# A fused hybrid layer on eight cores: K's third block begun in the ramp, x in halves, the index query rotated before the norm

## The edit

- The units are redealt: unit 3 is K's fourth k half (was unit 6), the query's units are 4, 5, 6, 8, V's are 7, 9, 10, 11. K's last two units are laid out block by block, so the first 256 columns of unit 2 (`EARLY`) are K's third block for k = 0 and 1. They are loaded, rounded and split by themselves.
- TensorE multiplies K's third block for k = 0 after x's first tile and for k = 1 after the second; x's tiles 1 and 2 are rounded and split in halves, tile 1 is also loaded in halves.
- The index query leaves PSUM without the norm, is rotated and transposed; the norm (squared) goes into the weights `wI`. The transposes of the norm and the logits are dealt out between half jobs of K's third and fourth block.
- GpSimd takes over the second copy of the query's rounded part, the small products of the norm, and half of the index key's rest. The index key's rounded part moves from GpSimd to ScalarE.
- V's first unit, the query's last and two more of V are loaded ahead of the gathers of K's rotated rows; ScalarE rounds units 7, 8 and 9 within the search.

```diff
-K_UNITS = (0, 1, 2, 6)
+K_UNITS = (0, 1, 2, 3)
-Q_UNITS = (3, 4, 5, 7)
-V_UNITS = tuple(range(8, 12))
+Q_UNITS = (4, 5, 6, 8)
+V_UNITS = (7, 9, 10, 11)
-PLACES = (0, 1, 2, 3, 4, 0, 1, 3, 2, 4, 0, 3)
+PLACES = (0, 1, 2, 3, 4, 0, 1, 2, 4, 0, 1, 3)
+HALVES = 3
+EARLY = slice(0, 2 * P)
-TASKS = {3: ["P"], 7: ["R4", "R5"], 8: ["R6", "R7"], 10: ["B"], 17: ["Q", "V0"], ...
+TASKS = {2: ["H7"], 3: ["H8"], 4: ["R4", "R5"], 5: ["H9"], 7: ["R6", "R7"], 9: ["P"], 12: ["B"], 18: ["Q", "V0"], ...
 # loads (SyncE)
-                sp.dma_start(first_b[:], t_in["first_b"]).then_inc(first_loaded[1], 16)
+                sp.dma_start(first_b[:, X_B], t_in["first_b"][:, X_B]).then_inc(first_loaded[1], 16)
+                sp.dma_start(unit_raw(K_UNITS[2])[:, EARLY], t_in["units"][K_UNITS[2]][:, EARLY]).then_inc(early_loaded, 16)
+                sp.dma_start(first_b[:, X_B.stop:], t_in["first_b"][:, X_B.stop:]).then_inc(first_loaded[2], 16)
...
+                load_unit(3)
                 for t in range(4, TILES):
                     load_rows(t)
                 sp.wait_ge(S["ki_sum"], 2)
...
-                load_unit(3)
...
+                for n in (7, 8, 9, 10):
+                    load_unit(n)
                 gather_k(0)
                 gather_k(1)
-                load_unit(8)
-                load_unit(7)
-                load_unit(9)
-                load_unit(10)
 # GpSimd
+            pool.wait_ge(S["w_lo"], 4)
+            pool.wait_ge(S["qi_hi"], 1)
+            g.tensor_scalar(qiH[HD:P, :, :], qiH[0:HD, :, :].bitcast(F32), 1.0, None, ALU.mult).then_inc(S["qi_hi"], 1)
+            halo = rstd[:, TILES - 2:TILES - 1]
+            pool.wait_ge(S["qi_hi"], 2)
+            pool.wait_ge(S["rstd_ready"], 1)
+            g.tensor_scalar(wI[:], w_raw[:], own, own, ALU.mult, ALU.mult).then_inc(S["wI_ready"], 1)
...
+            pool.wait_ge(S["ki_hi"], 2)
+            g.tensor_tensor(kiH[HD:P, HALF:SEQ], kk[0:HD, HALF:SEQ], kiH[0:HD, HALF:SEQ].bitcast(F32), ALU.subtract).then_inc(S["ki_rest"], 1)
 # TensorE
+            k_second(0, 2)
+            for k in range(1, HALVES):
...
+                if k == 1:
+                    k_second(1, 2)
...
-            for k in range(3):
-                k_second(k, 2)
-            norm_rows()
-            k_second(3, 2)
-            pe.wait_ge(S["rbc_ready"], 2)
+            k_second(2, 2)
+            k_second(3, 2, (0,))
             pe.wait_ge(S["iq_rope"], 6)
             for h in range(IH):
                 i = nc.tensor.transpose(pb[2][:, h * P:(h + 1) * P], iq[:, h * HD:h * HD + P], ident[:])
             i.then_inc(S["qiT_psum"], 1)
-            k_second(0, 3)
-            k_second(1, 3)
-            pe.wait_ge(S["ki_lo"], 2)
+            k_second(3, 2, (1,))
+            k_second(4, 2)
+            k_second(5, 2, (0,))
+            norm_rows(0)
+            k_second(5, 2, (1,))
+            norm_rows(1)
+            k_second(6, 2, (0,))
+            pe.wait_ge(S["ki_lo"], 1)
             pe.wait_ge(S["qi_hi"], 2)
             pe.wait_ge(S["qi_lo"], 2)
+            logits(0)
+            k_second(6, 2, (1,))
+            k_second(7, 2, (0,))
+            pe.wait_ge(S["ki_rest"], 1)
+            for j in (1, 2):
+                pe.wait_ge(S["k_raw"], j)
+                logits(j)
+            logits(3)
+            k_second(7, 2, (1,))
+            logits(4)
+            k_second(0, 3, (0,))
+            logits(5)
+            logits(6)
+            k_second(0, 3, (1,))
+            logits(7)
+            for k in (1, 2, 3):
+                k_second(k, 3)
+            pe.wait_ge(S["rbc_ready"], 2)
             for j in range(3):
...
+                own_unit(Q_BLOCK, j, 7)
             for k in range(4, KB):
...
+                k_second(k, 3)
 # ScalarE
+            round_unit(3)
             square_rows(4)
-            for t in range(5, TILES):
-                square_rows(t)
+            act.wait_ge(S["iq_psum"], 1)
+            A(iq[:, 0:IH * HD], pb[2][:, 0:IH * HD], ACT.Copy)
+            A(w_raw[:], pb[2][:, IH * HD:IQC], ACT.Copy).then_inc(S["iq_ready"], 1)
+            for t in (5, 6):
+                square_rows(t)
+            act.wait_ge(S["qiT_psum"], 1)
+            A(qiH[0:HD, :, :].rearrange("p h s -> p (h s)"), pb[2][0:HD, :], ACT.Copy).then_inc(S["qi_hi"], 1)
+            square_rows(7)
...
-            A(iq[:, 0:IH * HD], pb[2][:, 0:IH * HD], ACT.Copy, scale=own)
-            A(wI[:], pb[2][:, IH * HD:IQC], ACT.Copy, scale=own).then_inc(S["iq_ready"], 1)
...
-            for n in (7, 8, 9):
+            relu(0)
+            round_unit(4)
+            for j in range(1, len(LOGITS)):
+                relu(j)
+            for n in (5, 6):
                 round_unit(n)
```

More of the change, by code:

```diff
@@ L135 @@
 K_BANK = (3, 5, 0, 3)
+KI_BANK = (2, 7)
 CONV_BANK = {H_BLOCK: 0, C_BLOCK: 4}
@@ L287, in build @@
         row_loaded = [sem(f"row_loaded{t}") for t in range(TILES)]
-        first_loaded = [sem(f"first_loaded{n}") for n in range(2)]
+        first_loaded = [sem(f"first_loaded{n}") for n in range(3)]
         x_loaded = [sem(f"x_loaded{k}") for k in range(KB)]
+        x1_loaded = [sem(f"x1_loaded{n}") for n in range(2)]
         ki_w_loaded = sem("ki_w_loaded")
+        early_loaded = sem("early_loaded")
         iq_w_loaded = [sem(f"iq_w_loaded{a}") for a in range(2)]
@@ L308, in k_bank, with ki_bank, k_columns @@
             return pb[K_BANK[b] + n]
+        def ki_bank(n):
+            return pb[KI_BANK[n]]
+        def k_columns(unit, cb, kk_):
+            at = P * (4 * (cb - 2) + kk_ if unit in K_UNITS[2:] else 2 * kk_ + cb)
+            return slice(at, at + P)
         def ki_part(a):
@@ L338, in released @@
             if n in V_UNITS:
-                return (S["v_unit"], n - V_UNITS[0] + 1) if n < V_UNITS[-1] else (S["v_psum"], TILES)
+                return (S["v_unit"], V_UNITS.index(n) + 1) if n < V_UNITS[-1] else (S["v_psum"], TILES)
             if n in OUT_UNITS:
@@ L371, in unit_is_hi @@
             if n in V_UNITS:
-                return S["v_w_hi"], n - V_UNITS[0] + 1
+                return S["v_w_hi"], V_UNITS.index(n) + 1
             return S["w_hi"], sum(1 for m in range(n + 1) if m not in WHOLE_UNITS + V_UNITS)
@@ L411, in load_x @@
             def load_x(k):
+                if k == 1:
+                    for n in range(2):
+                        cols = slice(n * HALF, (n + 1) * HALF)
+                        sp.dma_start(xraw[:, k, cols], t_in["xT"][k][:, cols]).then_inc(x1_loaded[n], 16)
+                    return
                 sp.dma_start(xraw[:, k, :], t_in["xT"][k]).then_inc(x_loaded[k], 16)
@@ L432, in _ @@
                     sp.dma_start(iqraw[:, 4 * a:4 * a + 4, :], t_in["w_iq"][:, 4 * a:4 * a + 4, :]).then_inc(iq_w_loaded[a], 16)
-                load_unit(2)
+                sp.dma_start(unit_raw(2)[:, EARLY.stop:], t_in["units"][2][:, EARLY.stop:]).then_inc(unit_loaded[2], 16)
                 for a, table in enumerate((rotC, rotS)):
@@ L539, in split_k @@
                 g.tensor_tensor(KL[:, b, :], Kf[:, b, :], KH[:, b, :].bitcast(F32), ALU.subtract).then_inc(S["k_lo"], 1)
-            n = K_UNITS[2]
+            a, b = SECOND_PARTS
             pool.wait_ge(S["k2_hi"], 1)
[L543 to L553, removed]
+            g.tensor_tensor(unit_lo(2)[:, a], unit_raw(2)[:, a], unit_hi(2)[:, a].bitcast(F32), ALU.subtract).then_inc(S["k2_lo"], 1)
+            pool.wait_ge(*unit_is_hi(2))
+            g.tensor_tensor(unit_lo(2)[:, b], unit_raw(2)[:, b], unit_hi(2)[:, b].bitcast(F32), ALU.subtract).then_inc(S["w_lo"], 1)
+            split_unit(3)
+            pool.wait_ge(S["w_lo"], 4)
[5 more added lines that the diff above has]
+            g.tensor_scalar(wI[:], w_raw[:], own, own, ALU.mult, ALU.mult).then_inc(S["wI_ready"], 1)
+            g.tensor_scalar(half_rstd[:], own, 0.5, None, ALU.mult)
+            g.tensor_scalar(half_rstd2[:], own, 0.5, own, ALU.mult, ALU.mult)
+            g.tensor_scalar(r2_diag[:, HALO:OWN], ident[:], own, own, ALU.mult, ALU.mult).then_inc(S["r2_built"], 1)
+            g.tensor_scalar(r2_diag[:, 0:HALO], ident[:, P - HALO:P], halo, halo, ALU.mult, ALU.mult).then_inc(S["r2_built"], 1)
+            pool.wait_ge(S["r2_built"], 2)
+            pool.wait_ge(S["ki_hi"], 2)
+            g.tensor_tensor(kiH[HD:P, HALF:SEQ], kk[0:HD, HALF:SEQ], kiH[0:HD, HALF:SEQ].bitcast(F32), ALU.subtract).then_inc(S["ki_rest"], 1)
+            pool.wait_ge(S["ki_rest"], 1)
+            for n in range(4, 10):
                 split_unit(n)
@@ L598, in k_job @@
             def k_job(cb, n, k, unit, kk_):
-                wh = unit_hi(unit).rearrange("p (k c) -> p k c", k=4)[:, kk_, (cb % 2) * P:(cb % 2 + 1) * P]
-                wl = unit_lo(unit).rearrange("p (k c) -> p k c", k=4)[:, kk_, (cb % 2) * P:(cb % 2 + 1) * P]
+                wh, wl = unit_hi(unit)[:, k_columns(unit, cb, kk_)], unit_lo(unit)[:, k_columns(unit, cb, kk_)]
                 cols = slice(n * HALF, (n + 1) * HALF)
@@ L608, in _, with k_second @@
```

(130 more changed lines are left out.)

68 lines of the change are left out of this document (16 added, 52 removed).

## The program it belongs to

```python
xn = rms_norm(x, norm_pre_g)                     # x: 1024 x 1024 float32
proj = einsum("bsd,dp->bsp", xn, w_in)
h, b_gate, c_gate, z_conv, q, k, v, z_attn, q_idx, k_idx, w_idx = split(proj)
y_conv = b_gate * conv3_causal(c_gate * h) * silu(z_conv)
q, k, q_idx, k_idx = (rope_partial(a, pos, 16) for a in (q, k, q_idx, k_idx))
score = einsum("bqh,bqhs->bqs", w_idx / 2, relu(q_idx . k_idx / 8))   # 4 index heads of 64
sel = top_k(where(admissible, score, -inf), 256)
o = softmax(q . k[sel] / 8) . v[sel]             # 8 heads of 64
y = concat(y_conv, o * silu(z_attn)) @ w_out
x = x + rms_norm(y, norm_post_g)
```

## The kernel as it stood

| | |
|---|---|
| time, median of 2 runs | 191.78 us (191.63 to 191.94) |
| profiled execution, its own time | 192.06 us |
| its span on the slowest core | 190.1 us |
| span of the cores | 188.8 to 190.1 us |
| granted TensorE clock, the cores' means | 0.992 to 0.999 |
| busy: TensorE / VectorE / ScalarE / GpSimd | 96% / 69% / 65% / 63% |
| chain that ended last: TensorE / SyncE's queue / DMA | 68% / 12% / 9% |
| HBM read and written | 34.39 MB and 0.52 MB |

### Profiler output for the unedited kernel

The page is one execution under the profiler, slowest core; times in us unless marked ns, Lnnn a source line. Parts: engine busy times, 40 slices in busy tenths (PEclk is TensorE's granted clock), DMA queues, the critical chain, the costliest instruction groups (busy, mean ns, idle before and its releaser), DMA issues.

```text
span 190.1 us, 2851 instructions; the slowest of 8 cores (188.8 to 190.1 us)
## 1 busy us (share of the span) xinstructions
PE 181.9 (96%) x968; PEld 150.4 (79%) x968; DVE 131.7 (69%) x334; ACT 122.7 (65%) x218; POOL 120.2 (63%) x67
## 2 busy tenths in 40 slices
PE   6999999998999999999999999999999999999990
PEld 6858888885677888888888888999678767889970
DVE  0554710729995757998689999989767576977444
ACT  2676664886794476445566668693578888968460
POOL 1025000503759599694950599998899999977910
PEclk9999999999999999999999999999999999999997
DMA  6999999979846784964416539973576646477002
GB/s 140 304 321 296 328 292 302 342 205 252 248 64 209 206 219 81 309 127 72 190 26 104 208 94 330 312 244 128 196 246 221 226 129 211 143 236 278 0 0 110
DMA packets 13438, 37.78 MB, mean 199 GB/s; under 512 B 2144, under 2 KB 4320, under 8 KB 13424
## 3 DMA queue, kind: packets, MB, share of 16 engines
q1 hardware_dynamic: 13280, 37.34, 65.5%
q10 hardware_dynamic: 144, 0.26, 0.4%
HBM read 34.39 MB, written 0.52 MB: 184 GB/s over the span
## 4 chain that ended last, share of the span: by engine, by line
PE 68%; SPq 12%; DMA 9%; POOL 3%; DVE 2%; ACT 2%; issue 2%; DVEq 0%; ACTq 0%
PE banks L594 15%; PE banks L596 15%; PE banks L595 15%; DMA rows<-x_rows 9%; PE banks L688 8%; SPq L417 4%; PE banks L866 4%; PE banks L851 4%; PE banks L840 3%; POOL wlo L516 3%; SPq L412 2%; PE banks L677 2%; SPq L432 2%; SPq L435 1%; PE banks L724 1%
## 5 line engine op out<-in xcount | busy, mean ns | idle before, releaser
L516 POOL TENSOR_TENSOR wlo<-wraw,whi 128x1024 fp32r<-128x1024 f32 x25 | 59.3, 2398 | 12.5 <-ACT whi L909 10.2
L909 ACT ACTIVATE whi<-wraw 128x1024 fp32r<-128x1024 f32 x23 | 23.9, 1054 | 9.5 <-DMA wraw<-units 9.5
L594 PE MATMUL banks<-whi,xh 128*128 128x512 f32 x72 | 28.2, 392 | 0.0
L596 PE MATMUL banks<-whi,xl 128*128 128x512 f32 x72 | 28.0, 390 | 0.0
L595 PE MATMUL banks<-wlo,xh 128*128 128x512 f32 x72 | 28.0, 389 | 0.0
L594 PE MATMUL banks<-xh,whi 128*128 128x512 f32 x60 | 23.7, 395 | 0.1
L595 PE MATMUL banks<-xl,whi 128*128 128x512 f32 x60 | 23.4, 390 | 0.0
L596 PE MATMUL banks<-xh,wlo 128*128 128x512 f32 x60 | 23.4, 390 | 0.0
L1007 ACT ACTIVATE junk_high<-key,cand 128x512 bf16<-128x512 int16 x16 | 11.5, 721 | 10.3 <-DVE cand L1251 10.3
L1007 ACT ACTIVATE junk_low<-key,cand 128x512 bf16<-128x512 f32 x16 | 11.6, 723 | 9.2 <-DVE cand L1251 7.7
L537 POOL TENSOR_SCALAR KH<-Kf 128x1024 fp32r<-128x1024 f32 x4 | 11.1, 2778 | 9.2 <-DMA Kf<-rotG 9.2
(11 more groups left out here) (225 smaller groups left out, 455.2 us busy)
## 6 DMA issues: line engine op xcount, KB each, us to landing
wraw<-units SPq DMA_DIRECT2D x30, 512.0 KB, 4.7
rows<-x_rows SPq DMA_DIRECT2D x8, 512.0 KB, 17.2
xraw<-xT SPq DMA_DIRECT2D x7, 512.0 KB, 11.7
more_raw<-units SPq DMA_DIRECT2D x5, 512.0 KB, 4.7
whi_raw<-units SPq DMA_DIRECT2D x4, 512.0 KB, 5.9
iqraw<-w_iq SPq DMA_DIRECT2D x2, 520.0 KB, 21.6
adm<-admit SPq DMA_DIRECT2D x2, 512.0 KB, 5.7
xg<-own_T SPq DMA_DIRECT2D x1, 520.0 KB, 6.8
```

The costliest lines, as they stand in the source:

```text
L516: g.tensor_tensor(unit_lo(n), unit_raw(n), unit_hi(n).bitcast(F32), ALU.subtract).then_inc(S["w_lo"], 1)
L594: mm(acc, lh, rh, start=first, stop=False)
L596: return mm(acc, ll, rh, start=False, stop=last)
L909: A(unit_hi(n), unit_raw(n), ACT.Copy).then_inc(S["v_w_hi"] if n in V_UNITS else S["w_hi"], 1)
```

## Measured

Run time went up by 1.8%.

The change makes the kernel slower: the ratio to the kernel before is 1.018 (95% interval 1.015 to 1.021). The executions compared took 194.6 to 196.4 us against 191.6 to 192.4 us. (In some executions, of every kernel here, one die or both ran at a lower granted clock; the ratios leave those out, and single times are given where too few were left for an interval.)

A forecast was written before the change was run, and what follows sets the result against it. The prediction took TensorE to bound the kernel, idle only in a few places. Its sum was 191.8 - 1.0 (ramp) - 1.0 (index query) = 189.8 us, range 188.4 to 191.8 us.

The forecast's parts named there:

- two places: TensorE's idle time in the ramp and at the index query; each counted as 1.0 us gained.
- both places lie on TensorE's own path to the end: Step carrying the ramp's and index query's gains, 1.0 us each, through to the kernel's end.
- The ramp: First x matmul to third k step: 1.4 us idle, filled by 12 matmuls of K's third block; 1.0 us gained.
- The index query without the norm: Before the query's transposes: 1.0 us idle, as rotation waits for the norm; rotating without it gains 1.0 us.
- Nothing lost behind it: After the index query: seven smaller gaps close and open anew; no loss was subtracted from the sum.
- loaded behind unit releases: Rival at V's units: they wait too, alongside late serial steps, ending at 193 us; no chance of its own given.
- the norm's serial steps: Same rival, from norm to first logits: steps end 2 to 3 us late, with GpSimd copying; no separate chance.

## Afterwards

### Why the prediction was wrong

The forecast was 189.8 us, a gain of 2 us from two places; measured was a loss of 1.8%. Both places gave what they were meant to give, a little less than forecast. The step that failed is the one that carried them to the end: "both places lie on TensorE's own path to the end", so that everything behind the index query would go on as before, only sooner. A new wait of 1.6 to 3.1 us at V's fourth unit of weights, and the lower clock behind it, had no term in the sum.

- **The ramp, counted as 1.0 us.** With 12 more matmuls (2.7 us) ahead of it, the index query's first matmul starts 1.9 us later on the cores' mean (38.26 against 36.36 us): 0.8 us gained. On the slowest core it is only 0.1 us (38.74 against 36.16), as the early block waits 1.1 us there for its own split.
- **The index query without the norm, counted as 1.0 us.** Where TensorE starts V, the whole gain is 1.5 us on the mean: a matmul that came at 73.5 us just ahead of V now comes at 80.1 us behind 8.2 us of V. So this place gave 0.7 us. The wait ahead of the transposes (0.82 us on the slowest core) went. A new one came: the query now starts only when VectorE has read out the index key, and on three cores TensorE waits 0.3 to 0.8 us for that.
- **Nothing lost behind it, assumed.** This failed. From the same point of V to the first matmul of the scores TensorE needs 3.8 us more than before on the cores' mean (62.5 against 58.7 us).

The main cause, shown: in the queue of SyncE, which issues one transfer after another, the change puts the loads of V's units ahead of the gathers of K's rotated rows. The first of these loads waits until 61.7 us for a free place. The gathers, 7.8 us of issuing, used to fill such a wait; now they stand behind it and push the issue of V's fourth unit from 71.8 to 75.9 us. It lands at 83.6 us, its split ends at 88.8 us, and TensorE stands for 1.6 to 3.1 us. With the gathers put first again and all else kept, the ratio to the kernel before was 1.000 (0.998 to 1.002).

The new order does its harm together with a second part of the change. Before, SyncE had nothing to issue from 63.6 to 71.8 us, ahead of V's fourth unit, and the 7.8 us of gathers would have fitted there: by an estimate from its rows, with the gathers behind V's first loads, the queue would have reached the fourth at 71.3 us (62.1 us, plus 7.8 us of gathers and 1.4 us of two tables). What closed the gap is that the first place comes free 4.8 us later (61.7 against 56.8 us), because TensorE now finishes K's third block before it takes up the fourth. The later release alone, with the gathers first, cost at most 0.8 us of waiting; the new order alone was not run.

Two things made the loss larger. On six of the eight cores the granted clock fell behind the stand; on the slowest, 8 matmuls took 0.43 us each instead of 0.23, 1.6 us. With ten matmuls that nobody reads put ahead of the wait, the clock stayed at 1.00 on all cores, and the first score came 0.9 us sooner on their mean. And the stands differ from core to core, while the time is that of the slowest: the last matmul moved by 2.2 us on the mean and by 3.6 us on the slowest core.

Behind it stood a second limit. With only V's fourth unit loaded earlier, the kernel took 193.4 and 194.0 us: TensorE reached the projection z_attn sooner and waited there up to 1.3 us for GpSimd, whose splits of K start when the last gather has landed. With V's third unit rounded by ScalarE too, the ratio was 1.0105 (1.001 to 1.020): a lead of 1.3 us at the first score had turned into 0.3 us behind the kernel before at z_attn. Part of that wait is that GpSimd's splits of K, 4.7 us late, ran beside VectorE's running sum over the mask and took 23.5 us instead of 20.8; that the overlap slows them is read from the traces and not shown by a run.

The prediction had a rival with V's units "loaded behind unit releases", at 193 us. That is the right place, but it was tied to the norm's serial steps, its price was below the 194.6 to 196.4 us measured, and the range ended at 191.8 us. The rows to weigh it were in the trace of the kernel before. V's fourth unit was issued at 71.8 us and split at 82.9 us, and TensorE needed it at 86.8 us, a slack of 3.9 us. With the change the issue came 4.2 us later, the load took 1.8 us longer to land, and TensorE was there 1.2 us sooner; 7.2 us against a slack of 3.9 us leave 3.3 us, beside a stand of 3.1 us.

Not settled: with the gathers first, TensorE issues its last matmul 1.0 us ahead of the kernel before on the cores' mean, and the slowest core's span is shorter too (189.1 to 189.7 us in its four executions compared, against 189.6 to 190.8 us), but the times are equal. The time exceeds that span by 2.3 to 2.8 us there and by 1.8 to 2.0 us in the kernel before; where the difference comes from, no trace shows.

### What to carry to other kernels

When loads change places, follow the issuing queue and not only the data: a load that waits for a free buffer holds all behind it, and that wait is the cheapest place for small but slow-to-issue transfers. When jobs on the compute engine change places, work out anew when each buffer comes free; here a later release and a longer queue behind it met. For an operand on the path, write down when it is ready and when it is needed before the change; its slack, here 3.9 us, is what a reordering may spend. A gain at the front of a bound engine brings every later operand nearer to its deadline by the same amount.

### What the runs showed of the hardware

A stand of TensorE can cost more than its length. In the changed kernel's profile the clock fell behind recorded stands of 1.9, 1.9, 2.2, 2.6, 2.9 and 3.1 us and did not behind 1.6 and 2.0 us, so the length of the stand alone does not decide it. From the end of the stand to the first score TensorE needed 47.9 us on the six cores where the clock fell and 46.3 us on the two where it did not: the fall cost 1.6 us each time.

An issue by SyncE is not free: in the first group a gather within the core took 0.54 to 0.66 us of its queue for 32 or 64 KB, longer than the 0.33 to 0.43 us of the lone 512 KB load of V's fourth unit. The first gather of the second group took 3.40 us (1.14 us before); why is not shown.
